# Transfers of the softmax denominators moved one to three slots later in the instruction order

### What is the reference?

```python
# A: three dilated groups, combined by their softmax denominators
wts = jax.nn.softmax(jnp.stack(lses, axis=0), axis=0)
out_a = _merge_heads(jnp.sum(wts[..., None] * jnp.stack(outs, axis=0), axis=0))
# B: 2-D neighbourhood attention with a relative-position bias
p = jax.nn.softmax(sc, axis=(-2, -1))
out_b = jnp.einsum('bhrqjk,bhrjkd->bhrqd', p, v_rows)
# C: cross-attention into 256 memory tokens
p = jax.nn.softmax(sc, axis=-1)
out_c = jnp.einsum('bhqk,bhkd->bhqd', p, v)
y = (gates[:, :, 0] * ((out_a * jax.nn.silu(g_a)) @ w_branch_a)
     + gates[:, :, 1] * ((out_b * jax.nn.silu(g_b)) @ w_branch_b)
     + gates[:, :, 2] * ((out_c * jax.nn.silu(g_c)) @ w_branch_c))
```

### What was edited?

In the chains of branch A, the reciprocals come two slots after the row's transfer instead of one, the scratch write three instead of two, the read five instead of three and the products seven instead of five. In B and C, reciprocals and scratch write come five slots after the eviction instead of four, the read seven instead of five and the product ten instead of eight. The work itself is the same.

```diff
@@ a_final
         P.add("aden", j=r)
-        P.later(1, lambda: P.add("arec", j=r))
+        P.later(2, lambda: P.add("arec", j=r))
...
-        P.later(2, lambda: P.add("ascr", j=r))
-        P.later(3, lambda: P.add("aback", j=r))
-        P.later(5, prods)
+        P.later(3, lambda: P.add("ascr", j=r))
+        P.later(5, lambda: P.add("aback", j=r))
+        P.later(7, prods)
@@ fin
         P.later(1, lambda: P.add("fden", j=r))
-        P.later(4, lambda: (P.add("frec", j=r), P.add("fscr", j=r)))
-        P.later(5, lambda: P.add("fback", j=r))
-        P.later(8, prod)
+        P.later(5, lambda: (P.add("frec", j=r), P.add("fscr", j=r)))
+        P.later(7, lambda: P.add("fback", j=r))
+        P.later(10, prod)
```

### What does the profiler show before the change?

One profiled execution on the slowest core, in us unless ns is written; L12 is line 12 of the kernel. 1 busy time (PEld: TensorE's weight loads), 2 busy tenths in 40 slices (PEclk: granted clock), 3 DMA queues, 4 the chain that ended last, 5 costly groups with the idle time before them and its releaser, 6 DMA issues.

```text
span 982.4 us, 16611 instructions; the slowest of 8 cores (962.4 to 982.4 us)
## 1 busy us (share of the span) xinstructions
PE 930.6 (95%) x5520; PEld 483.5 (49%) x5520; DVE 426.0 (43%) x638; ACT 486.6 (50%) x736; POOL 215.9 (22%) x206
## 2 busy tenths in 40 slices
PE   2897999999999999999999799998999999999996
PEld 2554656655666665544445244443444444444443
DVE  3523235556443654453443355553322222222476
ACT  4745674445665445666666476663222222222343
POOL 0100000000220000222232244442833343433200
PEclk9998999999999999999999899999999999999999
DMA  8964523424524154642336533346370070200395
GB/s 237 265 111 114 114 55 55 75 46 94 119 38 86 39 97 104 152 93 61 81 53 112 98 50 56 54 43 102 96 132 17 1 126 4 41 3 1 103 319 199
DMA packets 46802, 89.54 MB, mean 91 GB/s; under 512 B 16256, under 2 KB 25472, under 8 KB 46080
## 3 DMA queue, kind: packets, MB, share of 16 engines
q1 hardware_dynamic: 38368, 58.07, 23.2%
q0 software_dynamic: 8352, 30.41, 19.6%
HBM read 100.71 MB, written 8.55 MB: 111 GB/s over the span
## 4 chain that ended last, share of the span: by engine, by line
PE 78%; DMA 11%; SPq 3%; ACT 2%; DVE 2%; issue 2%; POOL 0%; DVEq 0%; ACTq 0%; POOLq 0%
PE psall L1013 29%; PE psall L1103 15%; PE psall L991 9%; PE psall L1114 8%; PE psall L1128 6%; DMA scr_f<-cB 4%; PE psall L1037 3%; DMA cB<-arena 2%; PE psall L1061 2%; PE psall L1026 2%; DMA arena<-arena 2%; PE psall L1048 2%; DMA accn<-x 1%; ACT za L1156 1%; DVE accn L1342 1%
## 5 line engine op out<-in xcount | busy, mean ns | idle before, releaser
L1013 PE MATMUL psall<-hT,ring 128*128 128x512 bf16 x1568 | 372.2, 385 | 0.8 <-DVE hT L1303 0.8
L1013 PEld LDWEIGHTS psall<-hT,ring 128*128 128x128 bf16 x1568 | 143.5, 99 | 180.4 <-issue 30.7
L1217 ACT ACTIVATE pt<-psall 128x1024 bf16<-128x1024 f32 (+3 forms) x176 | 167.6, 952 | 23.8 <-PE psall L1026 12.0
L1103 PE MATMUL psall<-hT,ring 128*128 128x512 bf16 x736 | 173.9, 379 | 0.0
L1245 ACT ACTIVATE arena<-psall,mb_sb 128x512 f32<-128x512 f32 x92 | 63.3, 688 | 176.9 <-PE psall L1103 174.9
L1384 DVE SCALAR_TENSOR_TENSOR arena<-arena,psall 128x512 f32<-128x512 f32 x96 | 65.8, 687 | 178.1 <-PE psall L1114 157.8
L1186 ACT ACTIVATE arena<-psall 128x512 bf16<-128x512 f32 x128 | 76.5, 598 | 107.5 <-PE psall L1013 107.2
L991 PE MATMUL psall<-ring,hT 128*128 128x256 bf16 x1024 | 123.6, 276 | 5.9 <-DVE hT L1303 5.5
L991 PEld LDWEIGHTS psall<-ring,hT 128*128 128x128 bf16 x1024 | 104.9, 115 | 20.8 <-issue 11.0
L1103 PEld LDWEIGHTS psall<-hT,ring 128*128 128x128 bf16 x736 | 72.0, 98 | 86.9
L1333 DVE TENSOR_TENSOR pt<-pt,maskA 128x896 bf16<-128x896 bf16 (+1 forms) x80 | 54.8, 686 | 103.4 <-ACT pt L1217 103.3
(11 more groups left out here) (94 smaller groups left out, 806.9 us busy)
## 6 DMA issues: line engine op xcount, KB each, us to landing
ring<-w_in POOLq DMA_DIRECT2D x44, 512.0 KB, 7.2
out<-hT SPq DMA_DIRECT2D x16, 512.0 KB, 4.4
arena<-arena SPq DMA_DIRECT2D x96, 64.0 KB, 2.6
accn<-x SPq DMA_DIRECT2D x8, 512.0 KB, 13.1
accd<-x SPq DMA_DIRECT2D x8, 512.0 KB, 14.6
arena<-scr_f SPq DMA_DIRECT2D x32, 128.0 KB, 3.0
arena<-scr_f SPq DMA_DIRECT2D x16, 256.0 KB, 5.4
hT<-x SPq DMA_DIRECT2D x7, 512.0 KB, 5.7
```

The costliest lines, as they stand in the source:

```text
L1013: m = e.matmul(o, lhsT=wv[:, c, col:col + 128], rhs=hT[:, c, j["tb"] * 512:(j["tb"] + 1) * 512], start=(c == 0), stop=(c == 7))
L1103: m = e.matmul(bank(b0), lhsT=wv[:, c, a["nc4"] % 2 * 128:a["nc4"] % 2 * 128 + 128], rhs=hT[:, c, sl], start=(c == 0), stop=(c == 7))
L1217: e.activation(out=ps[j["ip"]][:, :, lo:hi], in_=sv[:, :, lo:hi], func=AF.Exp, scale=sc_c if kind == "scoreC" else 0.125).then_inc(s_exp, 1)
```

### What were the times without the change?

| what | value |
|---|---|
| time, median of 3 runs | 990.56 us (987.87 to 1058.59) |
| profiled execution: time / span of the slowest core | 983.4 / 982.4 us |
| spans of the cores | 962.4 to 982.4 us |
| TensorE busy | 930.6 us (95%) |
| ScalarE / VectorE / GpSimd busy | 486.6 / 426.0 / 215.9 us |
| the 96 slots of B and C in the trace | about 395 to 694 us |
| share of "DMA scr_f<-cB" and "DMA cB<-arena" in the chain that ended last | 4.0% and 2.3% |

### Faster or slower?

New time over old: 0.9898, so faster.

| | before | after |
|---|---|---|
| median | 990.67 us (987.87 to 1058.59, 4 runs) | 976.46 us (975.68 to 977.2, 4 runs) |
| ratio after / before | | 0.9898, 95% interval 0.9853 to 0.9943 |
| profiled execution, span of the slowest core | 982.4 us (core 4) | 975.4 us (core 5) |
| spans of the eight cores | 962.4 to 982.4 us | 961.1 to 975.4 us |

The ratio leaves out disturbed runs, such as the 1058.59 us in the table. In microseconds it is 10.1 (5.6 to 14.6) of 990.67; the medians alone lie 14.2 us apart, at the upper end of that.

A forecast was written before the change was run, and what follows sets the result against it. TensorE was taken to bound the kernel where the change acts. About 5 us (6.2 at most) from two stretches and perhaps another microsecond from the first attention stage took 990.6 us to 985 us, range 977 to 997 us.

The forecast's parts named there:

- TensorE sets the time: Where the change acts, TensorE bounds the kernel, busy in nearly every microsecond; slots before the merge last about 3.1 us each.
- the chains cost only where an in-order engine stands behind a landing: Transfer chains run beside TensorE and cost time only at such waits: 8.0 us idle in 545 to 562 and 660 to 675 us.
- one slot off each of two stretches: Two of six VectorE waits reach TensorE; one slot less each saves 6.2 us at most, about 5 us as likely.
- part of the wait staying: Part of the wait comes from the burst of weight loads, which stays, so about 5 us rather than 6.2 us.
- the slot was taken as 3.1 us: Slot length before the merge stage, from (694 - 395) / 96, used as the wait saved in each bad case.
- The microsecond more from branch A: First attention stage: it has only four such chains and gives perhaps another microsecond.
- The way to the other side: Denominator buffers keep 6.2 us instead of 12.4 before reuse; if overrun, evictions wait, about 1003 us; slower by over 2%: 0.04.

### Why the prediction came out as it did

Below, the stage of B and C is the time from VectorE's first mask of B to the first matmul of the merge; its floor is 252.7 us, which no core of any trace went under. A mask is VectorE's multiplication of B's exponentials by the bias factors, and the rows are the softmax denominators that VectorE waits for.

- That TensorE sets the time, and that the chains cost only where an in-order engine stands behind a landing, holds. Before the change six of eight cores lost 5 to 12 us in the stage of B and C. Changing B's and C's chains alone took 119 us of VectorE's waits for rows (summed over the cores) down to 16 and 42 us in two traces, and put 14 of 16 cores within 0.5 us of the floor.
- The main cause of the gain is that these stalls of B's and C's chains no longer reach TensorE: all its waits for VectorE between 515 and 680 us, summed over the cores, fell from 42.2 us to 4.8 and 7.8 us with those chains changed alone. With B's and C's chains changed alone the kernel took 0.9951 (0.9926 to 0.9976) and 0.9903 (0.9867 to 0.9939) of the time before; with all of it changed, 0.9898 and 0.9926. Two things act together. SyncE issues both scratch writes before it stands at the first one's landing, so that the next rows are not held behind two landings in a row (10.9 and 5.2 us on one core, while the DMA engines were full); and VectorE asks for its rows a slot later. The read one slot later alone took the waits to 40.3 us, the whole chain one slot later alone kept them at 112.6 us but let less of them reach TensorE; each gained about 5 us on the mean core in the stage of B and C and nothing in the time (0.9991 and 1.0018). Their traces have two and three cores left at over 255.5 us in that stage, and the slowest core counts.
- The step that came out too small is the size of the gain: one slot off each of two stretches, about 5 us, with part of the wait staying, and 985 us in all. The medians moved by 14.2 us, to 976.46 us, 0.5 us under the range of 977 to 997 us; the ratio gives 10.1 us (5.6 to 14.6), and the 5.6 us that were forecast lie at the very edge of that. How much is gained also depends on how the kernel before fared: it took 990.67, 977.1 and 982.89 us in three groups of runs, the changed one 976.46 and 976.4 in two of them, so it is partly luck how near a forecast of the time comes. The term was mis-sized in three ways. TensorE's stalls did not shrink by a slot, they all but went: B's and C's stage on the slowest core fell from 265.0 to 253.2 us with those chains changed alone, 11.8 us. The clock was left out: TensorE was idle for 10.0 us in that stage on core 5, 0.9 of which every core has, and the stage was 12.0 us over the floor, so by this estimate some 3 us went to the clock, which was 0.85 of full speed in 545 to 562 us there. And the slot was taken as 3.1 us from 395 to 694 us; by the first mask and the merge's first matmul it is 252.7 / 96 = 2.6 us.
- The microsecond more from branch A was there in A (320.6 to 319.6 us in the mean), but it was paid back in B and C: the four products of the third of A's chains now lie under B's first mask, which took 4.52 or 4.53 us in place of 0.87 to 1.62 on 7 of 16 cores (0.69 us before); those took 257.6 to 265.2 us in B and C, the other nine 252.8 to 255.9. That cost was not foreseen. With A's chains changed alone the kernel took 986.2 and 986.3 us in the two executions whose clock had not fallen, against 973.0 to 980.8 us before; and the whole change took 0.9926 where B's and C's chains alone took 0.9903, side by side. The intervals of the last two overlap, so that leaving A's chains as they were is better is likely and not proven.
- The way to the other side, that buffers come free too late when the product comes after 10 of 12 slots, left a trace but no cost that counts: after the change ScalarE waited at most 4.0 us once for a product before an eviction, VectorE at most 1.4 us. With the products alone two slots later the ratio was 0.9975 (0.9945 to 1.0006).

### What carries over to other kernels?

When an engine issues transfers in program order and stands at one's landing before it may issue the next, put all issues that are ready ahead of the first stand: two small writes in a burst then cost one landing, not two. A stall that hits some cores only is worth its size on the slowest, and half a cure may show nothing in the time while it shows in the mean core; so read every core's stage, not the time alone. And when work of GpSimd is moved, look at what VectorE does at its new place.

### What did the runs show that had not been expected?

- A mask on VectorE (two bf16 inputs of 128x1024) that met four GpSimd products in a row (the third of A's chains) took 4.52 or 4.53 us in 11 cases of 24 with A's chains changed, and in all 11 began 0.97 us after the first product's start; the other 13 took 0.87 to 1.62 us and passed after the first product; 12 of them began 0.18 to 0.95 us after its start, and one, on core 4 after the change, at 0.97 us as well. VectorE's evictions, one input of which lies in PSUM, ran through the same products in 1.1 us. By the Trainium skill, page "SBUF — State Buffer", section "SBUF: two separate sides", of a VectorE instruction with two SBUF inputs and a GpSimd instruction that reads SBUF, the one that starts first gets the port pair they share for the whole instruction, and the other fully blocks. The rows agree that it blocks; but in 11 cases it was blocked for all four instructions, not one. Why was not found.
- A scratch write of 2 to 4 KB took 13.23 us from issue to landing with the DMA share at 1.03, against 1.41 us in a quieter stretch (at 518.50 us in the chain of before, with the DMA share at 0.37 from 517 to 521 us).
- With A's chains changed alone, two cores ran about 150 us at a clock of 0.81 or less and were 16 us late by the end of A, in a part of the program where nothing had been changed. So the ratio of 1.0131, whose interval does not reach 1, was too large for the edit; but the two executions without the fall of the clock were still some 9 us over the median of before. It took both the clock of each core and each execution's time to tell the two apart.
- The merge (the gates and projections at the end) was cured on the way: before, some cores took 240.2 to 243.7 us from its first matmul to the output projection, and in every trace with any distance of B's and C's chains changed all took 238.2 or 238.3 us.
